# The first tile of each mixer in a room of its own, loaded in the seventh pair of the down projection

## The chip, the cores and the metric

One Trainium2 chip, eight cores. Each core computes one of the eight sequences of the batch with the same program and its own input; no core speaks to another. The metric is the device time of the slowest core in microseconds (us).

## What the kernel computes

A decoder trunk of two layers on x of 4096 tokens by 1024 features per core. Each layer: half-step SwiGLU, token mixer, half-step SwiGLU, gated embedding. Each sub-layer normalises its input (RMSNorm) and its output, and adds the output to the residual x.

```
for i in range(2):
    h = swiglu(rmsnorm(x, g[FFN1_PRE]), gate1, up1, down1);  x = x + 0.5 * rmsnorm(h, g[FFN1_POST])
    xn = rmsnorm(x, g[MIX_PRE])
    h = short_conv_mixer(xn, ...) if i == 0 else retention_mixer(xn, ...)
    x = x + rmsnorm(h, g[MIX_POST])
    h = swiglu(rmsnorm(x, g[FFN2_PRE]), gate2, up2, down2);  x = x + 0.5 * rmsnorm(h, g[FFN2_POST])
    x = x + rmsnorm((p[i] @ proj) * sigmoid(rmsnorm(x, g[PLE_PRE]) @ gate), g[PLE_POST])
```

The mixer of layer 0 multiplies xn by a 1024 x 3072 matrix, takes a causal convolution of width 3 and multiplies by a 1024 x 1024 matrix. The mixer of layer 1 (retention) projects xn to queries, keys, values and gates of four heads, rotates queries and keys by tables of cosines and sines, and runs chunks of 128 tokens with a state per head: masked scores times values, plus queries times state.

## The kernel before, in words

The program has eight sub-layers in a row, numbered 0 to 7: ffn, conv, ffn, ple, ffn, ret, ffn, ple. The residual lives in DRAM (`xs`), and so does the normalised input of the next sub-layer (`xn`). Work goes in 8 tiles of 512 tokens, or in 32 blocks of 128.

**An ffn sub-layer** first does the gate and up products of all tiles; the hidden values go to DRAM. Then comes the down projection, in 16 pairs of blocks, p = 0 to 15, each as seven half-size products (a Strassen scheme; line 1016) over sums of hidden values that VectorE makes (lines 1581 to 1587) and weights that GpSimd combined before. For each pair ScalarE and GpSimd combine product results, VectorE finishes them (lines 1594 to 1601), normalises and adds the residual (`post`, lines 1496 and 1500), and one pair later normalises the block for the next sub-layer (`tail`, line 1487). SyncE (SP) carries, per pair, two stores of x (line 1938), two stores of the normalised blocks (line 1943), two loads of x (line 1863) and the load of the hidden values of a pair three further on (line 1933). All of it is one queue: an instruction behind another one waits for it.

**A mixer tile's input** is loaded by `load_xn` (line 1914): one DMA that transposes 512 tokens by 1024 features of bf16 (1 MB) from DRAM into SBUF. It waits until the blocks are stored and the destination is free. Destinations are four buffers of 8 KB per partition in `scr`; a mixer uses tiles 0 and 1 alternately (`t % 2`). In a down projection `scr` also holds the sums of hidden values, so the loads of tiles 0 and 1 wait for the end of pair 14 (`dm`, lines 1899 and 1907). The step for tile 0 stands in the list in pair 15 (`nxt`, line 535), behind the two tails of that pair. Tile 1 of conv follows at the beginning of the mixer, that of ret after head 1 has begun.

**Steps.** `schedule` writes one list of steps, and each engine runs its own part of it in that order. Weights are in a ring of 136 cells of 1 KB per partition (`weight_plan`, `Ring`), taken in the order of the plan; an entry can be loaded when what lay in its cells is done. Within a down projection, `tick` puts at most one entry of the next stage into the list at every third pair, and up to two a pair from pair 13 on. Weight loads are issued by GpSimd (line 1743).

**PSUM** is four pairs of banks, taken in turn. A pair of the down projection takes two of them, free again after the `post` of its blocks.

**The first steps of conv:** for m = 0 to 7 TensorE does 24 matmuls (line 1038), ScalarE copies, VectorE multiplies, convolves and writes (lines 1626 to 1640, one m after the other). The bank pairs of m = 2 wait for the multiplication of m = 0 (`cu`), those of m = 3 for the last VectorE instruction of m = 1 (`bv`). On VectorE the steps of conv stand behind the tails of blocks 30 and 31.

**The first steps of ret:** SP loads the table of cosines and sines (`cs`), the mask, then tile 0. TensorE does eight projections of head 0 of eight matmuls each (lines 1135 and 1142: key, key, value, value, query, query, value, value); VectorE rotates the keys (lines 1515 to 1539), does the tails of blocks 30 and 31, then rotates the queries; the first scores (line 1175) wait for both. On GpSimd the statistics of these tails stand behind the last loads of weights, which wait for the table (`held == "cs"`). Masked scores are written into the unused end of the second table's buffer (`scm`), so the first of them waits (`tables_free`, line 1670) until blocks 30 and 31 are stored.

Of the kernel before, what the change touches and what calls it, by code (L numbers as in the profile page):

```python
# [6 lines left out]
BF16 = mybir.dt.bfloat16  # L7
AF = mybir.ActivationFunctionType
ALU = mybir.AluOpType

P = 128
# [64 lines left out]
def weight_plan():  # L76
    plan = []

    def w(stage, units):
        assert len(units) % 2 == 0  # L80
        plan.extend(("w", tuple(units[i:i + 2]), stage) for i in range(0, len(units), 2))

    def room(name, stage, cells):
        plan.append(("s", name, stage, cells))

    def ffn(i, l, k, stage):
        w(stage, ffn_units(l, k))
        room(("stg", i), stage + 1, STAGE * 8)
        room(("hid", i, 1), stage + 1, FC // 2)
        room(("hid", i, 0), stage + 1, FC // 2)  # L90
        plan.extend(("q", (i, j), stage + 1) for j in range(SETF))
        room(("hid", i, 2), stage + 1, FC // 2)

    def ple(l, stage):
        room(("px", l, 0), stage, 8)
        room(("p", l, 0), stage, 4)
        w(stage, ple_units(l))
        room(("px", l, 1), stage, 8)
        room(("p", l, 1), stage, 4)
        room(("px", l, 2), stage, 8)  # L100
        room(("px", l, 3), stage, 8)
        room(("p", l, 2), stage, 4)
        room(("px", l, 4), stage, 8)
        room(("p", l, 3), stage, 4)

    ffn(0, 0, 1, 0)
    w(2, conv_units())
    ffn(2, 0, 2, 3)
    ple(0, 5)
    ffn(4, 1, 1, 6)  # L110
    w(8, reta_units())
    room("a", 8, 4 * SCRA)
    room("b", 9, 4 * SCRB)
    w(9, retb_units())
    ffn(6, 1, 2, 10)
    ple(1, 12)
    return plan
# [49 lines left out]
def schedule(ring):  # L167
# [79 lines left out]
    def ffn(i, l, w, nxt, after):  # L247
# [54 lines left out]
        for p in range(NPAIR):  # L302
# [5 lines left out]
            if end:  # L308
                for j in range(SETF):
                    done((i, j))  # L310
            add("cp", i, p, 0)
# [38 lines left out]
    def conv(i, nxt):  # L350
        for t in range(NT):
            end = t == NT - 1
            tile_pace(min(t, 1))
            if end:
                add("xn", i + 1, 1)
            else:
                add("xn", i, t + 1)
            if t == 4:
                add("xn", i + 1, 0)
# [66 lines left out]
    def ret(i, nxt):  # L426
        def half(hd, g, j):
# [10 lines left out]
            if g == 0 and j == 0 and hd == 1:  # L438
                add("xn", i, 1)
                add("gain", 2 + 2 * i)  # L440
            if g in (0, 2):
# [86 lines left out]
    for i, (kind, l, w, npost, pre) in enumerate(SUBS):  # L528
# [5 lines left out]
        def nxt(i=i, after=after):  # L534
            if after in ("conv", "ret"):
                add("xn", i + 1, 0)
# [15 lines left out]
def xn_buffer(i, tag):  # L552
    kind = SUBS[i][0]
    if kind == "ffn":
        return (tag + SHIFT[i]) % 4
    if kind == "conv":
        return tag % 2
# [13 lines left out]
class Counts:  # L571

    def __init__(self, steps, ring):
# [9 lines left out]
        xbs, xouts, xns = [], [0] * 4, [0] * 4  # L583
# [140 lines left out]
    def room_left(self, name):  # L724
# [5 lines left out]
        if name[0] == "hid":  # L730
            p = max(n for n in range(NPAIR) if hid_buffer(n) == name[2])
            return [("dm", 7 * self.dq[name[1], p] - 3)]
        if name[0] == "px":
# [9 lines left out]
def build(T=SEQ):  # L743
# [50 lines left out]
    gtmp = sbuf("gtmp", [6, TT], F32)  # L794
    wring = sbuf("wring", [NCELL * CELL], BF16)
# [33 lines left out]
    xn = [scr_b16(8192 * j, KC, TT) for j in range(4)]  # L829
# [47 lines left out]
    scm = [tab[1][:, 3 * TT + 64 * j:3 * TT + 64 * (j + 1)].bitcast(BF16) for j in range(2)]  # L877
# [55 lines left out]
    s_xni = [enter(nc.semaphore("s_xni%d" % j)) for j in range(4)]  # L933
# [31 lines left out]
    def tensor(pe):  # L965
# [57 lines left out]
        def conv_in(i, t, m):  # L1023
            b = pair_of(("ci", i, t, m))
            bb = pair_of(("cb", i, t, m - m % 2)) + m % 2
            xt = xn[t % 2]
# [95 lines left out]
        def project(hd, g, j):  # L1122
# [4 lines left out]
            xt = xn[t % 2]  # L1127
# [50 lines left out]
        def retain(c):  # L1178
# [25 lines left out]
            pe.matmul(bo, scm[c % 2], v[:, n], start=hd < H and n == 0, stop=True).then_inc(S["in"], 1)  # L1204
# [271 lines left out]
    def vector(dve):  # L1476
# [72 lines left out]
        for s in steps:  # L1549
# [113 lines left out]
            elif k == "ra":  # L1663
# [4 lines left out]
                if c == 0:  # L1668
                    dve.wait_ge(S["mask"], 16)
                    tables_free(dve, 1)  # L1670
                dve.wait_ge(S["sk"], c + 1)
                dve.tensor_tensor(out=scm[c % 2], in0=psum[:, BS, 0:P], in1=mask[:, h], op=ALU.mult).then_inc(S["st"], 1)
# [159 lines left out]
    def sync(sp):  # L1832
# [37 lines left out]
        def load_xn(i, tag):  # L1870
# [24 lines left out]
            elif kind == "conv":  # L1895
                if tag > 1:
                    sp.wait_ge(S["ci0"], C.ci[i, tag - 2, KC - 1])
                else:
# [6 lines left out]
            else:  # L1905
                if tag < 2:
# [228 lines left out]
```

## Time and profile before

| | |
|---|---|
| median of three runs (lowest to highest) | 5547.81 us (5458.56 to 6359.43) |
| the profiled execution | 5455.01 us |
| its span on the slowest core (core 5) | 5453.5 us |
| spans of the eight cores | 5436.4 to 5453.5 us |
| granted clock, mean of each core | 0.988 to 0.991 |
| TensorE busy (matmul) | 5299.1 us, 97% of the span |
| VectorE, ScalarE, GpSimd busy | 2686.4, 1712.6, 1273.0 us |

The span runs from the first to the last instruction of a core. A line of a timeline gives start and duration in us; a bracket at its end gives the time that the engine was idle before it and what released it. A line number is that of the kernel before. Down projections follow the gate and up products: the first is from 643 to 914 us, the one before the second mixer from 3063 to 3329 us.

### The profile page before, as it was taken

To read this page: it belongs to the slowest core of one execution; us is meant where nothing else is said; L and a number is where in the kernel's file an instruction comes from. 1 tells how busy PE (TensorE), PEld (TensorE's weight loads), DVE (VectorE), ACT (ScalarE), POOL (GpSimd) and SP (SyncE) were. 2 spreads that over 40 slices of the span, in tenths; PEclk is the share of its full clock that TensorE was granted. 3 is DMA by queue.
4 is the path that set the end of the run, shared out by engine and by line. 5 is a ranking of instruction groups with operands and counts; after the bars stand their busy time and mean duration, and the time that the engine had idled before them with its cause. 6 is when DMAs were issued, how large, how long until landed. Compare 5 with 4: busy or idle time off the path is not lost.

```text
span 5453.5 us, 76569 instructions; the slowest of 8 cores (5436.4 to 5453.5 us)
## 1 busy us (share of the span) xinstructions
PE 5299.1 (97%) x24568; PEld 2397.4 (44%) x24568; DVE 2686.4 (49%) x3266; ACT 1712.6 (31%) x2893; POOL 1273.0 (23%) x1919
## 2 busy tenths in 40 slices
PE   8999998999999999989999998999999999999997
PEld 3444443444444444334444443444444444444443
DVE  2222387677212158772212586777644422123876
ACT  2221233333211123451111233666633321112343
POOL 1102443111000354451004442111211100024432
PEclk9999999999999999989999999999999999999998
DMA  8533389564422248997222487333579652223888
GB/s 182 151 106 96 117 251 230 139 155 132 103 74 70 78 143 255 250 274 160 76 70 89 145 258 187 73 70 71 113 181 182 169 124 76 70 70 121 263 233 238
DMA packets 662392, 797.00 MB, mean 146 GB/s; under 512 B 414320, under 2 KB 520816, under 8 KB 648176
## 3 DMA queue, kind: packets, MB, share of 16 engines
q1 hardware_dynamic: 536576, 572.88, 37.0%
q0 software_dynamic: 29680, 126.92, 12.6%
q10 hardware_dynamic: 95744, 92.30, 5.0%
q8 instruction: 206, 3.38, 0.3%
q14 instruction: 186, 1.52, 0.1%
HBM read 465.91 MB, written 308.28 MB: 142 GB/s over the span
## 4 chain that ended last, share of the span: by engine, by line
PE 90%; DMA 4%; SPq 3%; DVE 1%; issue 1%; ACT 0%; POOL 0%; DVEq 0%; POOLq 0%; ACTq 0%
PE ps L992 44%; PE ps L1016 18%; PE ps L1038 6%; PE ps L1230 4%; PE ps L1135 4%; PE ps L1142 4%; PE ps L1217 4%; PE ps L1051 2%; PE ps L1077 1%; PE ps L1193 1%; PE ps L1202 1%; SPq L1919 1%; SPq L1914 1%; DMA scr<-xn 1%; DMA xs<-xb 1%
## 5 line engine op out<-in xcount | busy, mean ns | idle before, releaser
L992 PE MATMUL ps<-scr,wring 128*128 128x512 bf16 x11264 | 2439.3, 380 | 8.6 <-DMA wring<-wpk 6.9
L992 PEld LDWEIGHTS ps<-scr,wring 128*128 128x128 bf16 x11264 | 1103.3, 98 | 1342.1 <-issue 18.8
L1565 DVE TENSOR_TENSOR gtmp<-gtmp,ps 128x512 bf16<-128x512 f32 x704 | 482.6, 687 | 1862.2 <-PE ps L992 1765.8
L1365 ACT ACTIVATE gtmp<-ps 128x512 f32<-128x512 f32 x704 | 420.0, 597 | 1963.8 <-PE ps L992 1909.7
L1016 PE MATMUL ps<-wring,scr 128*128 128x512 bf16 x3520 | 781.4, 379 | 0.0
L1716 POOL TENSOR_SCALAR stat<-stat 128x1 f32<-128x1 f32 x512 | 188.6, 368 | 1747.4 <-ACT junkx L1283 583.0
L1016 PEld LDWEIGHTS ps<-wring,scr 128*128 128x128 bf16 x3520 | 344.4, 98 | 415.6 <-issue 0.7
L1767 POOL CAST wring<-wring 128x512 bf16<-128x512 f32 x44 | 26.8, 609 | 1583.8 <-PE ps L992 1576.8
L1719 POOL TENSOR_TENSOR stat<-stat,negh 128x1 f32<-128x1 f32 x512 | 368.8, 720 | 76.2 <-POOL stat L1716 0.8
L1487 DVE SCALAR_TENSOR_TENSOR xo<-xb,stat,gr 128x1024 bf16<-128x1024 f32 x256 | 327.7, 1295 | 103.5 <-POOL stat L1719 58.3
L1038 PE MATMUL ps<-scr,wring 128*128 128x512 bf16 x1536 | 335.4, 381 | 15.1 <-DMA scr<-xn 15.1
L1496 DVE SCALAR_TENSOR_TENSOR ps<-ps,stat,gr 128x1024 f32<-128x1024 f32 x192 | 247.3, 1288 | 202.7 <-POOL stat L1719 202.6
L1016 PE MATMUL ps<-wring 128*128 128x512 bf16 x1408 | 326.5, 380 | 4.6 <-ACT gtmp L1385 4.6
L1283 ACT ACTIVATE junkx<-xb 128x1024 bf16<-128x1024 f32 x256 | 269.2, 1052 | 100.1 <-DVE xb L1500 90.8
L1293 ACT ACTIVATE junky<-ps 128x1024 bf16<-128x1024 f32 x128 | 131.1, 1024 | 457.4 <-DVE gtmp L1596 420.0
L1135 PE MATMUL ps<-scr,wring 128*128 128x512 bf16 x1024 | 244.1, 382 | 19.3 <-DMA scr<-xn 19.3
L1500 DVE TENSOR_TENSOR xb<-ps,xb 128x1024 f32<-128x1024 f32 x192 | 235.2, 1225 | 20.7 <-DVE ps L1496 0.9
L1142 PE MATMUL ps<-wring,scr 128*128 128x512 bf16 x1024 | 241.6, 379 | 0.0
L1038 PEld LDWEIGHTS ps<-scr,wring 128*128 128x128 bf16 x1536 | 150.7, 98 | 198.6 <-issue 19.2
L1230 PE MATMUL ps<-wring,scr 128*128 128x512 bf16 x1024 | 222.3, 379 | 0.0
L1016 PEld LDWEIGHTS ps<-wring 128*128 128x128 bf16 x1408 | 137.9, 98 | 172.6 <-issue 7.9
L1217 PE MATMUL ps<-scr,wring 128*128 128x512 bf16 x960 | 208.5, 379 | 0.0
(102 smaller groups left out, 4545.7 us busy)
## 6 DMA issues: line engine op xcount, KB each, us to landing
xs<-xb SPq DMA_DIRECT2D x224, 512.0 KB, 6.2
xb<-xs SPq DMA_DIRECT2D x224, 512.0 KB, 6.6
hid<-gtmp ACTq DMA_DIRECT2D x352, 256.0 KB, 2.2
wring<-hid SPq DMA_DIRECT2D x64, 1408.0 KB, 9.1
wring<-wpk POOLq DMA_DIRECT2D x146, 512.0 KB, 9.8
xn<-xo SPq DMA_DIRECT2D x248, 256.0 KB, 5.0
wring<-wqk POOLq DMA_DIRECT2D x44, 1024.0 KB, 5.7
xb<-x SPq DMA_DIRECT2D x64, 512.0 KB, 6.1
```

The costliest lines, as they stand in the source:

```text
L992: ins = pe.matmul(psum[:, b + g], wt[:, k * P:(k + 1) * P], xt[:, k], start=k == 0, stop=k == KC - 1)
L1016: ins = pe.matmul(psum[:, bank], lhs[:, j], weight_set(i, j)[:, wk], start=begin and j == 0, stop=j == SETF - 1, skip_group_check=True)
L1038: ins = pe.matmul(psum[:, bank], wt[:, k * P:(k + 1) * P], xt[:, k], start=k == 0, stop=k == KC - 1)
L1135: ins = pe.matmul(bank, wt[:, k * P:(k + 1) * P], xt[:, k], start=k == 0, stop=k == KC - 1)
L1142: ins = pe.matmul(bank, xt[:, k, n * P:(n + 1) * P], wt[:, (k % 2) * 512:(k % 2) * 512 + 512], start=k == 0, stop=k == KC - 1)
L1217: ins = pe.matmul(psum[:, bb + c % 2], wt[:, k * P:(k + 1) * P], xn[0][:, k], start=k == 0, stop=k == KC - 1)
L1230: ins = pe.matmul(psum[:, b + hf], yr[c // 8][:, c % 8, n * P:(n + 1) * P], wt[:, hf * 512:(hf + 1) * 512], start=c == 0, stop=c == 4 * H - 1)
L1283: act.activation(junkx[:], xb[:, slot], AF.Square, scale=1.0 / 32.0, accum_out=stat[:, 12 + r % 4:13 + r % 4]).then_inc(S["xsq"], 1)
L1365: act.activation(sg[c % 2], psum[:, b], AF.Silu).then_inc(S["sg"], 1)
L1487: dve.scalar_tensor_tensor(out=xo[:, (r - 1) % 2], in0=xb[:, slot], scalar=stat[:, 20 + r % 4:21 + r % 4], in1=gr[:, gs], op0=ALU.mult, op ...
L1565: dve.tensor_tensor(out=hs[hidden_buffer(t, f)][:, :, f % 2], in0=sg[c % 2].rearrange("p (h t) -> p h t", h=2), in1=psum[:, b + 1].rearran ...
L1719: pool.tensor_tensor(out=stat[:, out:out + 1], in0=stat[:, total:total + 1], in1=negh[:], op=ALU.pow).then_inc(S[powered], 1)
```

## The change

Two entries of eight cells (8 KB per partition) are put into the ring's plan, one ahead of the conv weights, one ahead of the retention weights. Tile 0 of each mixer is loaded there. The step stands in pair p = 6 of the down projection, ahead of that pair's other steps on SP; its load waits only for what lay in these cells before. The step in pair 15 now loads tile 1 (into the second `scr` buffer, after the end of pair 14), and the later steps for tile 1 are gone. The cells are given back after tile 0 has been used. The masked scores get a buffer of their own, and the wait for blocks 30 and 31 ahead of the first of them is gone. All entries behind a room are moved on in the ring by its eight cells; at ("px", 0, 0) the two plans meet again, and part again at the second room.

```diff
@@ weight_plan
     ffn(0, 0, 1, 0)
+    room(("x0", 1), 2, 8)
     w(2, conv_units())
...
     ffn(4, 1, 1, 6)
+    room(("x0", 5), 8, 8)
     w(8, reta_units())
@@ schedule: ffn
                     done((i, j))
+            if p == 6 and after in ("conv", "ret"):
+                need_unit(("x0", i + 1))
+                add("xn", i + 1, 0)
             add("cp", i, p, 0)
@@ schedule: conv
                 add("xn", i + 1, 1)
-            else:
+            elif t > 0:
                 add("xn", i, t + 1)
+            if t == 1:
+                done(("x0", i))
@@ schedule: ret
             if g == 0 and j == 0 and hd == 1:
-                add("xn", i, 1)
                 add("gain", 2 + 2 * i)
+            if g == 0 and j == 0 and hd == H:
+                done(("x0", i))
@@ schedule: nxt
             if after in ("conv", "ret"):
-                add("xn", i + 1, 0)
+                add("xn", i + 1, 1)
@@ xn_buffer
+    if kind != "ple" and tag == 0:
+        return 4 + i // 5
@@ Counts.room_left
+        if name[0] == "x0":
+            return [("ci0", self.ci[1, 0, KC - 1])] if name[1] == 1 else [("pj", 8 * H)]
@@ build
+    scm = sbuf("scm", [2, P], BF16)
-    xn = [scr_b16(8192 * j, KC, TT) for j in range(4)]
+    xn = [scr_b16(8192 * j, KC, TT) for j in range(4)] + [room_b16(("x0", i), 0, KC, TT) for i in (1, 5)]
-    scm = [tab[1][:, 3 * TT + 64 * j:3 * TT + 64 * (j + 1)].bitcast(BF16) for j in range(2)]
@@ tensor: conv_in, project
-            xt = xn[t % 2]
+            xt = xn[xn_buffer(i, t)]
...
-            xt = xn[t % 2]
+            xt = xn[xn_buffer(5, t)]
@@ vector: step "ra"
                 if c == 0:
                     dve.wait_ge(S["mask"], 16)
-                    tables_free(dve, 1)
                 dve.wait_ge(S["sk"], c + 1)
-                dve.tensor_tensor(out=scm[c % 2], in0=psum[:, BS, 0:P], in1=mask[:, h], ...)
+                dve.tensor_tensor(out=scm[:, c % 2], in0=psum[:, BS, 0:P], in1=mask[:, h], ...)
@@ sync: load_xn
             elif kind == "conv":
                 if tag > 1:
                     sp.wait_ge(S["ci0"], C.ci[i, tag - 2, KC - 1])
+                elif tag == 0:
+                    room_free(("x0", i))
                 else:
                     sp.wait_ge(S["dm"], 7 * C.dq[i - 1, NPAIR - 2])
...
-                if tag < 2:
+                if tag == 0:
+                    room_free(("x0", i))
+                elif tag < 2:
                     sp.wait_ge(S["dm"], 7 * C.dq[i - 1, NPAIR - 2])
```

## Rows read from the trace of the kernel before

**Rows 1.** The page, part 4: share of the chain that ended last, by engine.
```profile
PE 90%; DMA 4%; SPq 3%; DVE 1%; issue 1%; ACT 0%; POOL 0%; DVEq 0%; POOLq 0%; ACTq 0%
```

**Rows 2.** Waits of TensorE, whole span: line, releaser, us in total, times, longest.
```profile
PE ps L1135 <- DMA scr<-xn: 19.3, 1, 19.3
...
PE ps L1038 <- DMA scr<-xn: 15.1, 1, 15.1
```

**Rows 3.** Timeline of TensorE, end of first down projection: start, us, instruction, [idle before <-releaser].
```profile
906.97 7.29 PE L1016 MATMUL ps<-wring,scr 128*128 128x512 bf16 x33
...
929.35 44.12 PE L1038 MATMUL ps<-scr,wring 128*128 128x512 bf16 x192 [15.09 <-DMA scr<-xn]
```

**Rows 4.** Timeline of the SP queue in the same stretch.
```profile
911.29 13.06 SPq L1914 DMA_TRANSPOSE scr<-xn  x1
```

**Rows 5.** The chain in order of time: start, us, what; second pass over the projection.
```profile
987.28 41.44 PE ps L1038 x192
```

**Rows 6.** Timeline of VectorE around the first mixer's start.
```profile
923.75 1.28 DVE L1487 SCALAR_TENSOR_TENSOR xo<-xb,stat,gr 128x1024 bf16<-128x1024 f32 x1 [1.25 <-POOL stat L1719]
933.41 0.07 DVE L1621 MEMSET gtmp<- 128x16 f32 x1 [8.38 <-PE ps L1038]
933.65 0.17 DVE L1626 COPY gtmp<-gtmp 128x2 f32<-128x2 f32 x1 [0.17 <-DVE gtmp L1621]
935.65 0.69 DVE L1629 TENSOR_TENSOR gtmp<-gtmp,ps 128x512 f32<-128x512 f32 x1 [1.83 <-PE ps L1038]
...
939.04 0.69 DVE L1640 TENSOR_TENSOR scr<-gtmp,ps 128x512 bf16<-128x512 f32 x1 [0.17 <-DVE gtmp L1636]
```

**Rows 7.** Timeline of TensorE after two short pauses, in two down projections.
```profile
886.30 4.22 PE L1016 MATMUL ps<-wring 128*128 128x512 bf16 x11 [2.93 <-ACT gtmp L1385]
...
1990.80 2.53 PE L1016 MATMUL ps<-wring 128*128 128x512 bf16 x11 [1.68 <-ACT gtmp L1385]
```

**Rows 8.** Timeline of TensorE around the second mixer's start.
```profile
3321.86 7.29 PE L1016 MATMUL ps<-wring,scr 128*128 128x512 bf16 x33
3348.42 4.92 PE L1135 MATMUL ps<-scr,wring 128*128 128x512 bf16 x16 [19.28 <-DMA scr<-xn]
...
3367.43 0.27 PE L1175 MATMUL ps<-scr 128*128 128x128 bf16 x2 [3.73 <-DVE scr L1539]
3367.66 3.11 PE L1135 MATMUL ps<-scr,wring 128*128 128x512 bf16 x8
...
3378.20 1.89 PE L1135 MATMUL ps<-scr,wring 128*128 128x512 bf16 x8
```

**Rows 9.** Timeline of the SP queue there.
```profile
3330.64 11.52 SPq L1914 DMA_TRANSPOSE scr<-xn  x1
```

**Rows 10.** Timeline of GpSimd there.
```profile
3340.46 1.91 POOL L1743 DMA_DIRECT2D wring<-wpk  x3 [8.14 <-DMA xb<-c_cs]
3342.56 1.85 POOL L1743 DMA_DIRECT2D wring<-wpk  x3 [0.20 <-issue]
3358.78 0.22 POOL L1716 TENSOR_SCALAR stat<-stat 128x1 f32<-128x1 f32 x1 [14.37 <-ACT junkx L1283]
3359.15 0.57 POOL L1719 TENSOR_TENSOR stat<-stat,negh 128x1 f32<-128x1 f32 x1
```

**Rows 11.** Timeline of VectorE there.
```profile
3363.21 0.68 DVE L1515 TENSOR_TENSOR gtmp<-ps,xb 128x512 f32<-128x512 f32 x1
...
3366.60 0.68 DVE L1539 TENSOR_TENSOR scr<-scr,gtmp 128x512 bf16<-128x512 f32 x1
```

**Rows 12.** Timeline of the SP queue: seventh pair; another projection's fifth pair; a gate/up start.
```profile
744.52 0.33 SPq L1933 DMA_DIRECT2D wring<-hid  x1
748.12 0.33 SPq L1938 DMA_DIRECT2D xs<-xb  x1
...
2064.37 5.88 SPq L1919 DMA_TRANSPOSE wring<-xn  x1
...
2462.30 83.23 SPq L1914 DMA_TRANSPOSE scr<-xn  x1
```

More of the change, by code:

```diff
@@ L582, in __init__ @@
         self.pair, self.freed = {}, []
-        xbs, xouts, xns = [], [0] * 4, [0] * 4
+        xbs, xouts, xns = [], [0] * 4, [0] * 6
         hids, hls = [0] * 4, [0] * 3
@@ L932, in build @@
     s_xno = [enter(nc.semaphore("s_xno%d" % j)) for j in range(2)]
-    s_xni = [enter(nc.semaphore("s_xni%d" % j)) for j in range(4)]
+    s_xni = [enter(nc.semaphore("s_xni%d" % j)) for j in range(6)]
     s_p = [enter(nc.semaphore("s_p%d" % j)) for j in range(4)]
@@ L1203, in retain @@
             pe.wait_ge(S["st"], c + 1)
-            pe.matmul(bo, scm[c % 2], v[:, n], start=hd < H and n == 0, stop=True).then_inc(S["in"], 1)
+            pe.matmul(bo, scm[:, c % 2], v[:, n], start=hd < H and n == 0, stop=True).then_inc(S["in"], 1)
         def gates(t, c):
@@ L1669, in vector @@
                     dve.wait_ge(S["mask"], 16)
-                    tables_free(dve, 1)
                 dve.wait_ge(S["sk"], c + 1)
-                dve.tensor_tensor(out=scm[c % 2], in0=psum[:, BS, 0:P], in1=mask[:, h], op=ALU.mult).then_inc(S["st"], 1)
+                dve.tensor_tensor(out=scm[:, c % 2], in0=psum[:, BS, 0:P], in1=mask[:, h], op=ALU.mult).then_inc(S["st"], 1)
                 if rot2[0] is not None:
```

## The prediction

> **What bounds the kernel now.** I read the chain of waits first: TensorE holds 90% of it [rows 1], so only a pause of TensorE, or a slow stretch of it, can be won. The list of TensorE's waits then has two single pauses that end with a transposed load of a tile, 15.1 and 19.3 us, each met once, one at each mixer's first projection [rows 2]. The timelines show their cause. The last product of the first down projection ends at 906.97 + 7.29 = 914.26; the mixer starts at 929.35, 15.09 later [rows 3]. SP comes to the load of tile 0 only at 911.29, and the load holds its queue for 13.06 [rows 4]. At the second mixer the last product ends at 3321.86 + 7.29 = 3329.15, the load is issued at 3330.64 and TensorE starts at 3348.42 [rows 8, 9]. A second look shows what each pause costs behind itself: the first conv tile's 192 matmuls take 44.12 where the next tile's take 41.44 [rows 3, 5], 2.68 more, and the first 16 matmuls of ret take 4.92 where eight at full rate take 1.89 [rows 8].
>
> **What the change removes.** Tile 0 no longer waits for the end of pair 14, nor does its step stand in pair 15. Its four blocks were normalised by pair 2, so in pair 6 nothing it reads or overwrites is still in use. At the end of the projection TensorE can go straight on. The question is what is late next at each mixer.
>
> **Conv.** TensorE starts at 914.26 and needs 41.44 / 8 = 5.18 per m [rows 5]. Steps m = 0 and 1 find their banks free. Step m = 2 would start at 914.26 + 10.36 = 924.6, but its banks wait for VectorE's multiplication of m = 0, which stands behind the tail of block 31, over at 923.75 + 1.28 = 925.03 [rows 6]. From the memset to the end of the copy are 0.41, the multiplication takes 0.69 [rows 6]: 926.2 at best, a pause of 1.6. VectorE's work on one m, unhindered, is 939.04 + 0.69 - 935.65 = 4.1 [rows 6]. So m = 0 ends near 929.6 and m = 1 near 933.8; m = 3, which could start at 926.2 + 5.2 = 931.4, waits 2.4 for it. From m = 4 on TensorE is the slower again (5.18 against 4.1 a step). New pauses: 4.0. Such a pause may also slow what follows: after 1.68 eleven matmuls took 2.53, after 2.93 they took 4.22 [rows 7]. My 1.6 is like the first; 2.4 is nearer to the second, so I charge 4.22 - 2.54 = 1.7 once (bounds 0 and 3.4). Gain: 15.09 + 2.68 - 4.0 - 1.7 = 12.1; at most 17.8 (no new pause), at least 15.09 + 2.68 - 2 x 4.0 - 3.4 = 6.4 (pauses twice as long).
>
> **Ret.** TensorE starts at 3329.15 and does its eight projections of head 0 in 8 x 1.73 = 13.8 (eight matmuls in 41.44 / 24 [rows 5]), to 3343.0. But the table of cosines and sines is issued after the last stores as before, and GpSimd, which waits for it, goes on at 3340.46 [rows 10]: I take that as its landing. Rotating the keys takes 3366.60 + 0.68 - 3363.21 = 4.07 [rows 11], so keys are ready at 3344.5. GpSimd then issues the weight loads held back by the table: six took 3340.46 to 3342.56 + 1.85 = 3344.41 [rows 10], the shifted ring leaves seven, so 3345.1. The statistics of block 30 take 0.94 with their start-up (3358.78 to 3359.15 + 0.57 [rows 10]): 3346.0; block 31 the same, 3347.0. VectorE normalises both (1.28 each, as in [rows 6]) by 3348.6, then rotates the queries, 4.07: 3352.7. The first scores start near 3352.8 instead of 3367.43 [rows 8], 14.6 earlier. In front of them TensorE now stands still once for 9.8 instead of 3.73; the old pause was followed by eight matmuls of 3.11 instead of 1.89 [rows 8], so the loss of 1.2 is there already, and at most 1.5 more comes; I take none. At most (table early) the scores follow the projections at 3343.1: 24.3. At least, if the table lands as late as the tile does today, 3348.42 [rows 8], 8.0 after 3340.46: 6.6.
>
> **What costs nothing, and its cover.** The load in pair 6 is one more transposing DMA on SP, ahead of the tails of pair 6: the stores of x and of normalised blocks, two loads of x and one of hidden values are behind it. At that place SP has issued the hidden load at 744.52 and its next instruction is at 748.12 [rows 12], so 3.3 are idle. The nearest row is the load of the same size in the fifth pair of another projection: 5.88 on SP [rows 12], and TensorE had no pause in the pairs around it. So 2.6 of the new load delay the store of block 10, absorbed as 5.88 were; I take 0, and without that cover one pause like 2.93 + 1.7 [rows 7] per projection. No queue but SP's is passed. In each plan the room takes the turn of one weight load in the first twelve pairs, so two loads move to conv's start and one to ret's; those of the first steps are still loaded before, and GpSimd has nothing else to do there. The moved ring also changes which cells the hidden loads of the third and seventh sub-layers wait for, one earlier, one later; a pause there is 1.68 [rows 7]: I take -1.7 and +1.7, nil. The separate score buffer removes a wait of VectorE that ended with the store of block 31, but that stands behind the rotation here; nil, and with the buffer's 512 bytes no instruction is longer.
>
> **A rule against the rows.** The two loads that end the pauses hold SP for 13.06 and 11.52, the one in a quiet pair for 5.88, and one at a gate/up start, among many weight loads, for 83.23 [rows 4, 9, 12]. The Trainium skill, page "Advanced Engine Details and Errata", section "X-Bar Transpose (TRN2)", says that transpose DMAs are as fast as regular ones, at an expected 350 to 400 GB/s; 1 MB would then take some 2.8 us (an estimate from the page), which would fit SP's idle 3.3 and make a long hold impossible. By that page the sum is the same; the rows do not agree with it, so a long hold stays among the rivals.
>
> **The sum.** 12.1 + 14.6 = 26.7. The profiled execution is 5455.0 (span 5453.5), so 5428.3. Core 5 has the smallest pauses of the eight, so no other core should end last. The execution is 92.8 below the median shown, 5547.81, and 3.6 below the lowest; the same shift on the median gives 5521.
>
> **Rivals.**
> - *Nothing is late next.* Table and tails are early enough: 17.8 + 24.3 = 42.1, 5413. Against it, VectorE's tail ends at 925.03 and the table lands at 3340.46, both fixed by the same stores. 0.07.
> - *Ret gives little,* because seven weight loads, the tile 1 load now issued at 3330 and the table share the DMA engines: 12.1 + 6.6 = 18.7, 5436. For it, the load holds SP for 11.52 there [rows 9]; against it, that load is there today. 0.15.
> - *Pair 6 has a pause* in both projections, 4.6 each: 26.7 - 9.2 = 17.5, 5438. 0.10.
> - *Slower: SP is held for long in pair 6.* With 83.23 [rows 12] and only 5.88 absorbed, 77.4 a projection, 154.7 in all, less 26.7: 5583. It decides from a hold of 5.88 + 13.4 = 19.3 us on. Against it, there is one weight load in three pairs there, not a burst. 0.04.
> - *The load doesn't move the start:* something else, a weight or a bank, holds TensorE as long: 5455. 0.03.
>
> **How the numbers follow.** The forecast, 5428, has 0.61; its own range by the bounds above is 5413 to 5442. The rivals up to 5438 lie inside. The upper end has to take in that runs of this one program differ by more than the change: on the median's level the same gain gives 5521, and with 4 us for the terms 5525. So 5412 to 5525, which leaves out the two last ways of going and runs far above the median shown. A measurement of this kernel tells about 2% (110 us) from no change; a gain of 27 us is 0.5%. Only a long hold on SP, and not surely, is beyond it: faster 0.03, same 0.93, slower 0.04.
>
> **What would show it.** After: no wait of line 1038 or 1135 for a transposed load; in conv two pauses of some 2 us ahead of m = 2 and m = 3, released by VectorE, and the first tile over in about 47; in ret eight projections without a break, then some 10 us until the scores, released by VectorE's last rotation, with the table's landing ahead of it. SP shows the load in pair 6 at about 6 us, and TensorE no pause in pairs 6 to 9. I am wrong if TensorE stops in those pairs, if the pause before a mixer is still above 10 us, or if the first scores come less than 7 or more than 20 us earlier relative to the projection's end.

## The result, and the profile after

| | before | after |
|---|---|---|
| median of 15 runs (lowest to highest) | 5471.39 us (5455.03 to 6501.04) | 5453.92 us (5435.74 to 6096.09) |
| the profiled execution | 5455.01 us | 5441.55 us |
| its span on the slowest core (core 5 in both) | 5453.5 us | 5440.0 us |
| spans of the eight cores | 5436.4 to 5453.5 us | 5423.8 to 5440.0 us |

The ratio of the times is 0.9972, with a 95% interval of 0.9961 to 0.9983: some 15 us faster, which is no change by the bound of 2%. The forecast was 26.7 us faster. Executions in which one die ran at a lower clock are left out of the ratios; of the profiled ones only the cores of an undisturbed die are read, in two of them without the two slowest cores, and tables say how many are left.

The program does the same work on all cores, so each stage can be read eight times. The table gives medians over the eight cores, each stage read from the first and last matmul of its kind on that core, and beside them core 5, on which the forecast was made.

| stage, us | before | after | core 5: before | core 5: after |
|---|---|---|---|---|
| start to first down projection | 641.4 | 643.1 | 643.2 | 642.0 |
| first down projection | 269.0 | 266.1 | 271.0 | 266.1 |
| conv, from the last product to the next ffn | 462.6 | 446.2 | 459.7 | 446.1 |
| third sub-layer (ffn) | 875.3 | 874.1 | 875.8 | 873.9 |
| fourth sub-layer (ple) | 193.7 | 194.4 | 197.4 | 194.1 |
| fifth sub-layer (ffn) | 883.5 | 884.1 | 882.0 | 881.2 |
| ret, from the last product to the next ffn | 1065.6 | 1066.8 | 1063.1 | 1074.5 |
| seventh sub-layer (ffn) | 874.1 | 875.2 | 874.0 | 878.1 |
| eighth sub-layer (ple) | 180.2 | 178.9 | 187.2 | 184.2 |

Conv gave what it should and more; ret gave nothing, and on core 5 it lost 11.4. That core 5 as a whole still came out 13.5 faster, half of the forecast, is luck: the two terms of the forecast gave 13.6 - 11.4 = 2.2 there, the first down projection, for which the forecast had no term, 5.0, and the other 6.3 are the sum of differences from -4.1 to 3.3 in the other six stages. TensorE's waits in the changed kernel, line, releaser, us in total, times, longest:

```profile
PE ps L1205 <- DMA wring<-scr: 17.3, 3, 11.2
PE ps L1187 <- DVE scr L1551: 16.4, 1, 16.4
...
PE ps L1028 <- ACT gtmp L1397: 2.7, 1, 2.7
PE ps L1050 <- DVE scr L1652: 2.1, 1, 2.1
PE ps L1050 <- DVE gtmp L1641: 1.7, 1, 1.7
```

Both waits of [rows 2] are gone (their lines are L1147 and L1050 now). In their place stand the two short ones of conv at the bottom, and two long ones of ret at the top. Conv on TensorE, start, us, instruction, [idle before <-releaser]:

```profile
900.74 7.29 PE L1028 MATMUL ps<-wring,scr 128*128 128x512 bf16 x33
907.86 10.52 PE L1050 MATMUL ps<-wring 128*128 128x512 bf16 x48
920.13 5.34 PE L1050 MATMUL ps<-wring 128*128 128x512 bf16 x24 [1.75 <-DVE gtmp L1641]
927.57 26.06 PE L1050 MATMUL ps<-wring 128*128 128x512 bf16 x120 [2.10 <-DVE scr L1652]
```

Where [rows 3] has 15.09 of idle time, the mixer now starts on the last product, stops for 1.75 ahead of m = 2 and 2.10 ahead of m = 3, and its last 120 matmuls take 26.06, which is full rate. The start of ret on TensorE, where [rows 8] has the 19.28:

```profile
3295.96 7.29 PE L1028 MATMUL ps<-wring,scr 128*128 128x512 bf16 x33
...
3313.44 3.62 PE L1154 MATMUL ps<-wring 128*128 128x512 bf16 x16
3333.47 0.37 PE L1187 MATMUL ps<-scr 128*128 128x128 bf16 x2 [16.41 <-DVE scr L1551]
3333.70 3.57 PE L1147 MATMUL ps<-wring 128*128 128x512 bf16 x8
3348.49 1.01 PE L1205 MATMUL ps<-scr,wring 128*128 128x512 bf16 x2 [11.22 <-DMA wring<-scr]
...
3349.72 3.51 PE L1147 MATMUL ps<-wring 128*128 128x512 bf16 x8
```

The projections run through. Then TensorE stands 16.41 for the rotated queries, does the scores, and stands again, 11.22, ahead of L1205. That is the first update of the retention state; it multiplies the transposed keys, which two transposing DMAs (`turn_k`, L1974) bring from `scr` into `wring`. The queue that issues them, and the weight loads on GpSimd's queue (the chain's two DMA pieces behind them: start, us, what):

```profile
3310.13 0.67 SPq L2018 DMA_DIRECT2D xb<-c_cs  x1
...
3311.75 10.32 SPq L1929 DMA_TRANSPOSE scr<-xn  x1
3324.28 3.01 SPq L1974 DMA_TRANSPOSE wring<-scr  x2
```

```profile
3320.47 1.20 POOL L1754 DMA_DIRECT2D wring<-wpk  x2 [14.06 <-DMA xb<-c_cs]
3321.86 1.87 POOL L1754 DMA_DIRECT2D wring<-wpk  x3 [0.19 <-issue]
3323.92 1.20 POOL L1754 DMA_DIRECT2D wring<-wpk  x2 [0.19 <-issue]
```

```profile
3310.13 9.57 DMA xb<-c_cs
...
3325.88 22.38 DMA wring<-scr
```

So the later of the two key transposes, 256 KB together, is under way for 22.38 us, behind tile 1's load on its own queue and beside seven weight loads of 512 KB that were issued from 3320.47 to 3325.12. The wait at L1205 was there on all eight cores, 10.0 to 11.9 us long, so it is no accident of one core. TensorE ran those stretches at its lower level (busy us of TensorE, its weight loads, VectorE, ScalarE and GpSimd with their instructions, then granted clock, share of the DMA engines, GB/s):

```profile
3324.00:3336.00 12.00, 2.53 (x8) 1.01 (x9) 6.65 (x9) 0.00 (x0) 3.35 (x6) 0.50 1.04 160
3336.00:3348.00 12.00, 1.27 (x3) 0.15 (x1) 0.69 (x1) 0.00 (x0) 0.00 (x0) 0.50 1.03 169
```

Granted 0.50 is 1.2 GHz of 2.4; the clock had fallen while TensorE stood for 16.41; eight matmuls of 512 columns take 3.51 there and 1.89 later on. The 3.57 ahead of the wait cost nothing, since TensorE had to wait for the keys anyway; the 3.51 behind it cost 1.6.

### The profile page after: what moved, and what is told of

Read it like the earlier page. It is cut to its first block, busy times and chain, and to the rows that moved or that the text cites. A ratio compares the mean times of both kernels' runs of the same rounds, so it can differ in the third digit from the quotient of the medians.

```text
span 5440.0 us, 76560 instructions; the slowest of 8 cores (5423.8 to 5440.0 us)
## 1 busy us (share of the span) xinstructions
PE 5294.9 (97%) x24568; PEld 2396.4 (44%) x24568; DVE 2683.6 (49%) x3266; ACT 1711.9 (31%) x2893; POOL 1268.6 (23%) x1919
## 4 chain that ended last, share of the span: by engine, by line
PE 90%; DMA 4%; SPq 2%; DVE 2%; issue 1%; ACT 1%; POOL 0%; DVEq 0%; ACTq 0%; POOLq 0%
PE ps L1004 44%; PE ps L1028 18%; PE ps L1050 6%; PE ps L1242 4%; PE ps L1229 4%; PE ps L1147 4%; PE ps L1154 4%; PE ps L1063 2%; DMA xs<-xb 1%; PE ps L1089 1%; PE ps L1205 1%; PE ps L1214 1%; SPq L1929 1%; SPq L1934 1%; PE ps L1216 0%
## 5 line engine op out<-in xcount | busy, mean ns | idle before, releaser
L1004 PE MATMUL ps<-scr,wring 128*128 128x512 bf16 x11264 | 2438.1, 380 | 8.2 <-DMA wring<-wpk 6.7
L1004 PEld LDWEIGHTS ps<-scr,wring 128*128 128x128 bf16 x11264 | 1103.1, 98 | 1340.8 <-issue 16.6
L1028 PE MATMUL ps<-wring,scr 128*128 128x512 bf16 x3520 | 781.3, 379 | 0.0
L1778 POOL CAST wring<-wring 128x512 bf16<-128x512 f32 x44 | 26.8, 608 | 1580.7 <-PE ps L1004 1565.3
L1050 PE MATMUL ps<-scr,wring 128*128 128x512 bf16 x1344 | 291.3, 379 | 0.0
L1242 PE MATMUL ps<-wring,scr 128*128 128x512 bf16 x1024 | 222.3, 379 | 0.0
L1147 PE MATMUL ps<-scr,wring 128*128 128x512 bf16 x896 | 212.2, 380 | 0.0
L1154 PE MATMUL ps<-wring,scr 128*128 128x512 bf16 x896 | 211.7, 379 | 0.0
L1229 PE MATMUL ps<-scr,wring 128*128 128x512 bf16 x960 | 208.5, 379 | 0.0
L1050 PEld LDWEIGHTS ps<-scr,wring 128*128 128x128 bf16 x1344 | 131.4, 98 | 158.7 <-issue 0.3
```

What stands on the lines that cost most here:

```text
L1004: ins = pe.matmul(psum[:, b + g], wt[:, k * P:(k + 1) * P], xt[:, k], start=k == 0, stop=k == KC - 1)
L1028: ins = pe.matmul(psum[:, bank], lhs[:, j], weight_set(i, j)[:, wk], start=begin and j == 0, stop=j == SETF - 1, skip_group_check=True)
L1050: ins = pe.matmul(psum[:, bank], wt[:, k * P:(k + 1) * P], xt[:, k], start=k == 0, stop=k == KC - 1)
L1147: ins = pe.matmul(bank, wt[:, k * P:(k + 1) * P], xt[:, k], start=k == 0, stop=k == KC - 1)
L1154: ins = pe.matmul(bank, xt[:, k, n * P:(n + 1) * P], wt[:, (k % 2) * 512:(k % 2) * 512 + 512], start=k == 0, stop=k == KC - 1)
L1229: ins = pe.matmul(psum[:, bb + c % 2], wt[:, k * P:(k + 1) * P], xn[0][:, k], start=k == 0, stop=k == KC - 1)
```

## Two theories, and what is read to tell them apart

Where did the 14.6 us of ret go? **Theory 1:** tile 1's load, which the change put ahead of the key transposes on SP, holds them up. **Theory 2:** the seven weight loads do. Behind both stands the rival that the transposes are slow at this place whatever surrounds them, and beside them the question which stages moved because of the early loads, and which because the room shifts the ring. The table is the key to all runs below: median us from the last product of the down projection to the first scores and to the first update, the time from issue to landing of the key transposes of heads 0 and 1, and the length of the mixer.

| kernel (cores read) | first scores | first update | keys of head 0 | keys of head 1 | mixer |
|---|---|---|---|---|---|
| before (8) | 39.6 | 42.5 | 7.6 | 5.1 | 1065.6 |
| after (8) | 26.2 | 41.8 | 24.0 | 6.6 | 1066.8 |
| after, once more (6) | 26.8 | 40.8 | 23.4 | 5.6 | 1065.7 |
| conv alone (4) | 39.5 | 42.8 | 7.0 | 4.7 | 1064.8 |
| late tile 1 (4) | 25.7 | 38.3 | 20.9 | 5.0 | 1063.0 |
| late weights (6) | 22.2 | 25.8 | 3.8 | 23.5 | 1062.1 |
| both late (4) | 21.4 | 25.0 | 3.8 | 4.6 | 1065.5 |
| ring only (4) | 41.4 | 44.3 | 10.1 | 5.1 | 1067.4 |
| scores' buffer back (4) | 27.4 | 40.9 | 22.8 | 4.3 | 1068.7 |
| weights spread (4) | 23.7 | 27.3 | 3.7 | 10.8 | 1051.0 |
| weights spread, table early (8) | 17.9 | 21.2 | 3.8 | 9.0 | 1043.8 |

## Experiment 1: the conv part alone

```diff
-    room(("x0", 5), 8, 8)
-            if p == 6 and after in ("conv", "ret"):
+            if p == 6 and after == "conv":
...
+    scm = [tab[1][:, 3 * TT + 64 * j:3 * TT + 64 * (j + 1)].bitcast(BF16) for j in range(2)]
```

> The change for the convolution mixer alone: its first tile in a room of its own, loaded in the seventh pair; the retention mixer and the scores' buffer as before. Times are medians over the eight cores of a profiled execution: before, the stretch from the last product of the first down projection to the first product of the next feed-forward took 462.6 us and the retention mixer's 1065.6; in the changed kernel 446.2 and 1066.8. Theory: the whole gain is the convolution's, the retention part gives nothing. Then here: 446 and 1066, and a ratio to the kernel before of 0.996 to 0.998, the same as the whole change (0.9972). Rival: the retention part does give some of what the sum had (14.6 us) and the convolution's gain is partly run variation. Then the convolution's stretch stands at 450 or more, or the ratio at 0.999 or more.

Measured: conv 447.8 us (446.1 to 447.8 on four cores), first down projection 266.1, ret 1064.8, and the seventh sub-layer without its pause, 873.9. Their spans are 5421.3 to 5424.6 us, where the same cores have 5423.8 to 5436.3 in the changed kernel and 5436.4 to 5450.1 before. A single comparable run, 5455.4, gives no ratio. The stages are as the theory has them: all that the change gave stands in the conv part, and in the first down projection, whose part is the ring's by experiment 5.

## Experiments 2 to 4: tile 1 later, the weights later, both

```diff
 # late tile 1: back to its old step, behind turn_k(0)
             if g == 0 and j == 0 and hd == 1:
+                add("xn", i, 1)
                 add("gain", 2 + 2 * i)
...
 # late weights: behind the tails of blocks 30 and 31, and released by the keys' landing
-        holder[0] = "cs"
-        need_unit("a")
-        holder[0] = None
...
                 flush()
                 add("cs", 1)
+                holder[0] = "kt"
+                need_unit("a")
+                holder[0] = None
...
+            elif held == "kt":
+                pool.wait_ge(s_ktm[0], 32)
```

> The changed kernel, with the retention mixer's second tile loaded where the kernel before loaded it: behind the key transposes of head 0 on SP's queue and not ahead of them. In the changed kernel (medians over eight cores) the first scores stand 26.2 us after the last product of the down projection and the first state update 41.8, since the key transposes land some 22 us after their issue; in the kernel before the update came 2.9 us after the scores. Theory 1 (the second tile's load is what the key transposes stand behind): the first update comes at 29 to 33 us, the mixer takes 1055 to 1058 us, ratio to the kernel before 0.995 to 0.9955. Theory 2 (the seven weight loads released with the rotation table share the DMA engines with the key transposes): first update still at 40 to 43, mixer 1065 to 1068, ratio 0.997. Rival (neither: the transposes are slow at this place whatever stands around them): as theory 2.

> The changed kernel, with the seven weight loads that were released by the rotation table released by the landing of head 0's key transposes instead, and put behind the row statistics of the last two row blocks on POOL's queue. Theory 2 (these loads are what delays the key transposes): first update at 29 to 33 us after the last down product (41.8 in the changed kernel), mixer 1055 to 1058, ratio 0.995 to 0.9955. Theory 1 (the second tile's load is): first update still at 40 to 43 us, the mixer 1065 to 1068, ratio 0.997. If both have a part, some 35 us. What it could cost: weights of head 2 and 3 that come late show as waits of the projections for weights, none before.

> The two moves together: the second tile's load behind the key transposes, and the seven weight loads released by their landing. Theory 1, theory 2 and both of them alike: key transposes land some 4 us after issue as in the kernel before, the first update stands at 29 to 33 us after the last down product, the mixer at 1054 to 1058, ratio to the kernel before 0.995. Rival (the transposes are slow at this place for another reason, the stores of the last row blocks or the second table among them): first update at 38 to 43 us, mixer 1063 to 1068, ratio 0.997.

**Late tile 1** brought the first update only 3.5 us forward, from 41.8 to 38.3; its key transposes still took 20.9. Theory 1 falls, but for these 3.5. The times of these three kernels (0.9993, 0.9989 and 0.9977 of before, intervals of 0.3 to 0.6% to each side) tell them apart neither from before nor from the changed kernel; the stages do.

**Late weights** brought it 16 us forward, to 25.8, better than expected, and the transposes took 3.8. Theory 2 holds there, and the rival that the transposes are slow at this place whatever surrounds them falls. Of the 16 us, 4.0 lie ahead of the scores (26.2 to 22.2): the edit also put the loads behind the statistics of blocks 30 and 31 on GpSimd. Yet the mixer won 4.7 us only (3.3 over all eight cores), where I had expected 9 to 12. TensorE in that kernel (core 2):

```profile
3324.72 0.37 PE L1187 MATMUL ps<-scr 128*128 128x128 bf16 x2 [10.71 <-DVE scr L1551]
...
3328.32 0.95 PE L1205 MATMUL ps<-scr,wring 128*128 128x512 bf16 x2
...
3358.00 1.01 PE L1205 MATMUL ps<-scr,wring 128*128 128x512 bf16 x2 [11.02 <-DMA wring<-scr]
```

Head 0 passes, and 30 us later head 1 meets the wait that head 0 was spared: 9.8 to 11.9 us on the eight cores. Its transposes were issued into the same burst of seven loads, behind the stores of blocks 30 and 31 and the second table on SP (SP's queue, then the chain):

```profile
3334.36 14.15 SPq L1976 DMA_TRANSPOSE wring<-scr  x2
```

```profile
3335.79 21.96 DMA wring<-scr
```

**Both late** was expected at 1054 to 1058 and took 1065.5, a miss for both theories. Here tile 1's load met the burst (core 1, SP, then TensorE):

```profile
3323.28 2.49 SPq L1978 DMA_TRANSPOSE wring<-scr  x2
...
3332.96 28.43 SPq L1933 DMA_TRANSPOSE scr<-xn  x1
...
3362.09 2.49 SPq L1978 DMA_TRANSPOSE wring<-scr  x2
```

```profile
3366.98 1.01 PE L1207 MATMUL ps<-scr,wring 128*128 128x512 bf16 x2 [15.61 <-DMA wring<-scr]
```

The load held SP's queue for 28.43 us, and head 1's transposes behind it were issued only at 3362.09; once issued, they took 4.6. The long hold that I had set on the seventh pair exists, but here, beside the weights.

The issue and landing records of these kernels, of before and of after agree on one thing. The later of the two key transposes that meet the weight loads lands just behind the last of these loads: 0.9 to 1.0 us behind it on all eight cores before (six loads), 0.3 to 0.4 on all eight after (seven), 0.4 to 0.5 with tile 1 late, and with the weights late it is head 1's that land so, 0.8 behind (median). In none of these kernels were the two key transposes over before the burst was; the packets, further down, show why.

## Experiment 5: the ring's shift alone

```diff
 # before, with both rooms in the plan and nothing in them
+    room(("x0", 1), 2, 8)
+    room(("x0", 5), 8, 8)
...
```

> The kernel before with the two 8 KB rooms taken from the weight ring and nothing put into them: the first tiles, the scores and every wait as before. Medians over cores: the first down projection took 270 us before and 266.1 in the changed kernel, the third sub-layer's feed-forward 875.3 and 874.1, the seventh's 874.1 and 875.2. Theory: these three moves are the ring's, since the room shifts the weight loads that POOL issues between the steps of the down projections. Then here, without any early load: 266 us, 874 and 875.2, the convolution's stretch as before (462 us) and the retention mixer as before (1065 to 1068), ratio 0.999 to 1.0. Rival: the early load in the seventh pair, or the second tile's load at its end, does it; then the first down projection stands at 268 to 272 here. Second point: if the retention mixer is 2 us or more over the kernel before here, the weight loads of which seven and not six are held are part of what it lost.

Measured: first down projection 266.1 us on all four cores, third sub-layer 873.9, seventh 875.1, conv 463.0, ret 1067.4; ratio 0.999 (0.9947 to 1.0033). So the three small moves of the down projections are the ring's, as the theory said: the pause of [rows 7] at 886.30 goes without any early load. What in the moved plan removes the pause I did not isolate. Ret is 1.8 us worse than before, just under the 2 us at which I would have blamed the seventh held load: tile 0 comes later (first projection at 21.8 instead of 19.9), and the key transposes take 10.1 instead of 7.6, so that they land 40.9 us after the last product instead of 36.1.

## Experiment 6: the weight loads one by one, and the table early

```diff
 # spread: no hold, one load behind each of the first updates
-        holder[0] = "cs"
-        need_unit("a")
-        holder[0] = None
...
-                pump(2, None, hd // H == NT - 1)
+                pump(1 if c < 4 * 3 else 2, None, hd // H == NT - 1)
 # table early, on top: the first tile's table in 6 KB of its own, loaded in the eighth pair
+    room(("t0",), 8, 6)
...
+            if p == 7 and after == "ret":
+                need_unit(("t0",))
+                add("cs", 0)
...
             if end and after == "ret":
-                add("cs", 0)
                 add("mask",)
```

> The changed kernel, with the seven weight loads that were released together by the rotation table issued one behind each of the first seven state updates. With the loads released by the landing of head 0's key transposes (the run before) the first update came at 26.8 us after the last down product and not at 41.8, but the transposes of head 1's keys then waited 11 us for the same burst, and the mixer was 1063.5. Theory (the burst delays whichever transposes follow it): no burst, so no such wait at either place: first update at 25 to 29 us, no later wait over 3 us in the first tile, mixer 1049 to 1054, ratio to the kernel before 0.994 to 0.995. Rival (any weight load beside a key transpose costs some microseconds): seven smaller waits of 1 to 3 us in the first two heads, mixer 1056 to 1064, ratio 0.996.

> As the run before (weight loads one behind each update), and the rotation table of the first tile in 6 KB of its own, loaded in the eighth pair of the down projection, so that it no longer waits for the stores of the rows whose buffers it takes. In the changed kernel the table was issued 7 us after the last down product and landed 9.6 us later, and the first keys were rotated only then. Theory (with tile and table both there the start is bound by the rotations of keys and queries on the vector engine, some 4 us each and 2.5 us for two row blocks between them): first scores at 16 to 19 us after the last down product, first update at 19 to 23, mixer 1043 to 1050, ratio 0.993 to 0.9945. Rival (the key transposes then stand behind the second tile's load, which is still moving): first scores as said, first update at 25 to 29 as without the table, mixer 1049 to 1054.

**Spread:** the first update came at 27.3 us, no later wait in the first tile was over 1.3, and the mixer took 1051.0 us (1047.4 to 1053.8), 15.8 less than in the changed kernel. TensorE, and GpSimd's weight loads, one behind each update (core 6):

```profile
3333.37 0.37 PE L1184 MATMUL ps<-scr 128*128 128x128 bf16 x2 [9.70 <-DVE scr L1548]
3333.60 3.57 PE L1144 MATMUL ps<-wring 128*128 128x512 bf16 x8
3336.97 1.06 PE L1202 MATMUL ps<-scr,wring 128*128 128x512 bf16 x2
```

```profile
3340.52 0.62 POOL L1751 DMA_DIRECT2D wring<-wpk  x1
3345.41 0.62 POOL L1751 DMA_DIRECT2D wring<-wpk  x1
3350.11 0.62 POOL L1751 DMA_DIRECT2D wring<-wpk  x1
```

There is no idle time ahead of the update. Head 1's transposes still take 10.8 us beside single loads, but they were issued at 3343.57, and the four chunks of head 0 (4.6 to 4.9 us each, by the steps of GpSimd's loads) cover them. The rival, seven small waits, falls.

**With the table early** the scores came at 17.9 us on every core, the update at 21.2, the mixer took 1043.8: 23.0 less than in the changed kernel (core 4):

```profile
3318.76 3.62 PE L1157 MATMUL ps<-wring 128*128 128x512 bf16 x15
3326.42 0.27 PE L1190 MATMUL ps<-scr 128*128 128x128 bf16 x2 [4.04 <-DVE scr L1554]
...
3329.33 1.06 PE L1208 MATMUL ps<-scr,wring 128*128 128x512 bf16 x2
```

The remaining 4.04 are the rotation of the queries, which VectorE begins when the tails are over. This comes near the rival of my forecast that I called "nothing is late next": the scores come 21.7 us earlier than before, where it had 24.3.

For the times of the whole program these two and the changed kernel were run in a second series:

> The run spread_table once more, for its time beside the changed kernel's on one chip: its stages gave 1043.8 us for the retention mixer against 1066.8 in the changed kernel and 1065.6 before, and 446.2 against 446.2 and 462.6 for the convolution's stretch. Theory (the stages add up in the whole): 12.9 us of the changed kernel's span and 23.0 more, a ratio to the kernel before of 0.993 to 0.9945. Rival (the slowest of eight cores takes back a part, since the cores' other stages vary by some 10 us): 0.995 to 0.997.

> The changed kernel itself once more, as the mark for the run before: a ratio to the kernel before of 0.996 to 0.998, first update 40 to 44 us after the last down product on all cores. If the wait for the key transposes were a matter of one execution, some of the cores here would show the first update at 30 us or less.

> The run spread once more, for its time: mixer 1051 us where the changed kernel has 1066.8, so 12.9 + 15.8 us of the span, a ratio to the kernel before of 0.994 to 0.9955. Rival (the slowest core takes back a part): 0.9955 to 0.997.

Spread: ratio to before 0.9925 (0.9888 to 0.9962) here, 0.9956 (0.9904 to 1.0008) in the first series. With the table early: too few comparable runs for an interval, 5426.0 in the first series and 5423.1 and 5431.5 here, where the 21 of before beside them took 5452.0 to 5524.2; the mixer was 1045.1. The changed kernel: 0.9984 (0.993 to 1.0039), first update at 39.5 to 47.2 us on six cores, none near 30. So by the second series spread is some 40 us faster than the kernel before, with an interval of 21 to 61, below the bound of 2%; the interval of the first just takes in no change, and the medians of the spans and the mixer account for some 29. That it beats the changed kernel is shown in the stages (spans of 5407.4 to 5429.1 us against 5423.8 to 5440.0), while the intervals of the two ratios overlap.

## Experiment 7: the scores' buffer taken back

```diff
-    scm = sbuf("scm", [2, P], BF16)
+    scm = [tab[1][:, 3 * TT + 64 * j:3 * TT + 64 * (j + 1)].bitcast(BF16) for j in range(2)]
...
                     dve.wait_ge(S["mask"], 16)
+                    tables_free(dve, 1)
```

> The changed kernel with the masked scores back in the second table's slot, behind the stores of the last two row blocks. My forecast priced the buffer at nothing. In the traces of the changed kernel these two stores land 43.6 to 45.9 us after the last down product on cores 0 and 2 (40.0 before), and the first scores are masked at 28.5. Theory: with the wait back, masking waits for these stores, the first update comes at 45 to 47 us and not at 41.8, and the mixer takes 1069 to 1073 us. Rival (nothing, as the forecast has it): first update at 41 to 43, mixer 1065 to 1068.

Measured: first update at 40.9, so my place was wrong, since that product needs no masked scores. The next one does (core 4):

```profile
3349.12 1.01 PE L1205 MATMUL ps<-scr,wring 128*128 128x512 bf16 x2 [10.54 <-DMA wring<-scr]
3353.80 0.59 PE L1216 MATMUL ps<-scr,xb 128*128 128x512 bf16 x1 [3.67 <-DVE xb L1684]
```

TensorE waits 2.4 to 3.7 us more on the eight cores, and the mixer takes 1068.7, 1.9 and 3.0 more than the changed kernel's two readings. The buffer is worth 2 to 3 us, not nothing, by that wait; the mixer's times alone, whose two readings of one kernel differ by 1.1, would not show it. The stores of blocks 30 and 31 stand in the same queue behind the key transposes, and land late with them.

## Why the prediction was right and where it was wrong

- **Conv: right in mechanism and size.** Forecast 12.1 on core 5, measured 13.6. The two pauses came where they were put, 1.75 and 2.10 where 1.6 and 2.4 were forecast, both released by VectorE. The 1.7 charged for a lower clock behind them did not come; that is about the difference. Over the cores the gain is 16.4, since the other seven began with larger pauses.
- **Pair 6: right.** The load held SP for 10.13 (row below), not the 5.88 of the row that I took, and the store behind it went from 748.12 [rows 12] to 753.32; TensorE did not stop in the pairs around it. On core 5 the load of the second mixer's tile held SP for 10.93, and TensorE did not stop there either.

```profile
743.08 10.13 SPq L1929 DMA_TRANSPOSE wring<-xn  x1
753.32 0.50 SPq L1953 DMA_DIRECT2D xs<-xb  x1
```

- **The ring's shift: right for the third and seventh sub-layers** (1.2 less and 1.1 more; nil together), **missed for the first**, whose pause of [rows 7] I had read only for what follows a pause. It gave 3.0 over the cores, 5.0 on core 5.
- **Ret, up to the scores: right over the cores, too good on core 5.** First scores 13.4 us earlier (39.6 to 26.2) where 14.6 was forecast. On core 5 it was 8.1: the table landed 16.5 us after the last product (3310.13 + 9.57) where I had taken 11.3 from before; the median of the cores is 12.4, and core 5's is the latest. The table was issued 3.0 us after the last product (median of the cores), instead of 0.4, so the prediction's "as before" was not so in time; with the rooms alone (experiment 5) it is 3.6, which points at the moved ring, but I did not isolate it.
- **Ret, behind the scores: wrong, and this is the step that failed.** The sum ends with "The first scores start near 3352.8 instead of 3367.43 [rows 8], 14.6 earlier", as if the scores were the end of the start. Behind them the first update waits for the key transposes, which have no term in the sum. Before, they landed 36.1 us after the last product and the scores came at 39.6: 3.5 us of cover, invisible as a wait. The change moved the scores forward and the landing back, by 5.5 us, since that followed the last of the weight loads released by the table (35.2 before, 41.2 after); with the rooms alone, so with seven loads and tile 0's load where it was, the keys land at 40.9, and the kernel with the late tile 1 puts 3.5 down to tile 1's load. With the 41.6 at which they now land, the update comes at 41.8, against 42.5 before: of the 13.4 us only 0.7 reach the first update. The kernel with the late weights shows that it was these loads (25.8 without them), and the one with the spread weights that the gain was there to be had (15.8 against the changed kernel, 14.6 against before).
- **The loss behind the pause: mis-sized.** I took none and bounded it at 1.5; eight matmuls at the lower clock cost 1.6. The rest of the mixer, from the first update on, is 2.7 longer over the cores; 0.9 of it lies between the first update and the second scores, 0.5 in the wait at the start of the last tile (5.88 instead of 1.93 on core 5). What the other 1.3 are I did not find.
- **The rivals.** "Ret gives little", with 0.15, had the right culprits, the burst of weight loads and, for 3.5 us, tile 1's load, but put them on the table's landing and not on the keys'. Its 5436 is nearer to the profiled execution's 5441.6 than the forecast's 5428. The long hold on SP did not come in pair 6.
- **The score buffer at nil: wrong by 2 to 3 us**, for the cause of experiment 7. I had argued that the stores stand behind the rotation; behind the key transposes they land much later.

Why a transpose beside the loads takes so long is in the packets. The Trainium skill, page "DMA: Bandwidth & Descriptors", section "Queues, rings and completion order", says that each DMA engine takes turns between the queues that have work for it, a packet at a time. The trace of the changed kernel agrees, in the profile's packets: from 3331 to 3346 us, with the keys on SP's queue (q1) and the weights on GpSimd's (q0), both queues got through the same number (packets, MB, share; core 5):

```profile
q0 software_dynamic: 650, 2.39, 97.0%
q1 hardware_dynamic: 651, 0.16, 8.0%
```

But the weights' packets are 2.39 / 0.16 = 15 times as large. At that rate the 256 KB of keys let 15 x 0.26 = 3.9 MB of weights pass, more than the 3.67 MB of all seven loads together: that is why the keys land just behind the last load, whether tile 1's load is there or not. Before, the keys were issued when three or four of the six loads had landed, and lost less. A plain transfer fits too: in the kernel with the late weights the second table, 768 KB, was issued behind six of the seven loads and took 20.1 us on core 2, but landed ahead of three of them; from 3336 to 3346 us both queues there got through 347 and 346 packets, with 1.27 and 0.78 MB, so that 2.3 KB of SP's queue went through a turn, where the keys had 0.25.

## What to carry to other kernels

When a wait is removed, list everything that the next two or three instructions behind it need, and for each its landing in the trace of before, also where it shows no wait today: a landing just ahead of its need is the new bound. A small transfer that the path needs must not be issued into a burst of bulk loads, least of all one whose packets are small; release the loads one by one behind the work that paces their use, since a later release of the same burst only hands the wait to the next user. And read a stage on all cores of one execution: eight readings told 3 us apart where the times of whole runs could not.

## What the runs showed of the hardware

- Two key transposes of 128 KB each take 3.7 to 3.8 us from issue to landing with no weight load beside them, 7.6 and 10.1 at the tail of six and seven loads, and 21 to 24 in the midst of seven; they land 0.3 to 1.0 us behind the last of these loads. In 15 us beside them their queue and the weights' got through 651 and 650 packets, but 0.16 and 2.39 MB.
- A transposed load of 1 MB holds the issuing queue itself, on core 5 for 5.88 [rows 12] to 13.67 us around the down projections, and for 28.43 beside seven weight loads; whatever stood behind it on that queue was not issued before.
- DMA engines counted as fully busy moved 160 to 169 GB/s in the stretch with the wait, and 304 GB/s at a share of 0.92 from 3244 to 3264 us, in the down projection ahead of it: the share alone does not tell what a burst moves.
- While TensorE stood for 16.41 us its granted clock fell to 0.50, and two runs of eight projections with the second wait between them took 3.57 and 3.51 us instead of 1.89.
